# Expert blocks of 32 rows in four column quarters of the array, down products one block behind

### What does this kernel compute?

```python
def routed_experts(x, expert_ids, gates, wg, wu, wd):
    # exact and dropless: the T * TOP_K = 4352 assignments, sorted by expert
    ...
    def run_block(args):
        tok, gate, e = args
        xb = x_pad[tok]
        hdn = jax.nn.silu(xb @ wg[e]) * (xb @ wu[e])
        return (hdn @ wd[e]) * gate[:, None]
```

### Which lines change?

Blocks have 32 rows, at least two an expert. A row of the input is gathered in four quarters of 256 values, one in each quarter of the partitions, and two transposes turn all of them. Gate and up products, and down products, run in four column quarters. The hidden values of a block are one 128 x 128 piece, turned once. The down products of block g are issued after the gate and up products of block g + 1 and its successor's transposes, across the border of experts too; one more call of down closes the stage. The result of a block is stored by four transfers of 32 KB instead of two of 128 KB. ScalarE loads its sigmoid table ahead of the loop, the counts by expert are summed by two scans, GpSimd copies the offsets of the next gather ahead of its release, and y_rows has one block more.

```diff
-BLOCK = 64
-
-
-MAX_BLOCKS = T * TOP_K // BLOCK + N_EXPERTS
+BLOCK = 32
+
+
+MIN_BLOCKS = 2
+MAX_BLOCKS = T * TOP_K // BLOCK + MIN_BLOCKS * N_EXPERTS
+N_IOTA = 256
 N_KEPT = 12
-PACK = 64
+PACK = 128
...
+        xg = sb("xg", [128, 256])
+        xT = sb("xT", [128, 2, 128])
+        sg = sb("sg", [128, 128])
+        hid = sb("hid", [128, 128])
+        hT = sb("hT", [128, 128])
+        y = sb("y", [128, 256])
...
-                        eng.wait_ge(ev("y_made"), done)
+                        eng.wait_ge(ev("y_made"), done + 1)
...
-                for n in range(NT):
-                    src = PT[:, :, :].rearrange("p a b -> p (a b)")[:, 32 * n:32 * n + 32] if n < NT - 1 else PY[:, 0:32]
-                    step(eng.tensor_tensor(carry[:, n + 1, :], carry[:, n, :], src, ALU.add))
-
-                step(eng.tensor_scalar(blocks_f[:, 0, :], carry[:, NT, :], float(BLOCK - 1), None, ALU.add))
+                for h, experts_of in enumerate((slice(0, CUT), slice(CUT, N_EXPERTS))):
+                    n = NT * (experts_of.stop - experts_of.start)
+                    step(eng.tensor_tensor_scan(carry[:, experts_of, :].rearrange("p e n -> p (e n)"), restart[:, experts_of, :].rearrange("p e n -> p (e n)"),
+                                                PTY[:, h, 0:n], 0.0, ALU.mult, ALU.add))
...
-                with eng.Fori(0, total(eng)) as g:
-
-                    for j in range(2):
-                        gate, up = PG[:, j, 0:128], PG[:, j, 128:256]
-                        eng.wait_ge(ev("sigmoid_made"), g * 2 + (j + 1))
-                        eng.tensor_tensor(sg[:, j, :], sg[:, j, :], gate, ALU.mult).then_inc(ev("silu_made"), 1)
-                        eng.wait_ge(ev("silu_made"), g * 2 + (j + 1))
-                        eng.tensor_tensor(hid[:, j, :], sg[:, j, :], up, ALU.mult).then_inc(ev("hid_ready"), 1)
-                        eng.wait_ge(ev("h_turned"), g * 2 + (j + 1))
-                        eng.tensor_copy(hT[:, j, :], PH[:, j, 0:128]).then_inc(ev("hT_kept"), 1)
-                    eng.wait_ge(ev("y_made"), g + 1)
-                    eng.wait_ge(ev("y_out"), g * 32 + 32)
+                def keep_y(g):
+
+                    eng.wait_ge(ev("y_made"), g)
+                    eng.wait_ge(ev("y_out"), g * 64)
                     eng.tensor_copy(y[:, :], PY[:, :]).then_inc(ev("y_kept"), 1)
+
+                n_blocks = total(eng)
+                with eng.Fori(0, n_blocks) as g:
+                    eng.wait_ge(ev("sigmoid_made"), g + 1)
+                    eng.tensor_tensor(sg[:, :], sg[:, :], PG[:, 0, 0:128], ALU.mult).then_inc(ev("silu_made"), 1)
+                    eng.wait_ge(ev("silu_made"), g + 1)
+                    eng.tensor_tensor(hid[:, :], sg[:, :], PG[:, 0, 128:256], ALU.mult).then_inc(ev("hid_ready"), 1)
+                    eng.wait_ge(ev("h_turned"), g + 1)
+                    eng.tensor_copy(hT[:, :], PH[:, 0, 0:128]).then_inc(ev("hT_kept"), 1)
+                    keep_y(g + 1)
+                keep_y(n_blocks + 1)
...
+                eng.preload_act_table_set("sigmoid_and_others")
                 eng.wait_ge(ev("table_ready"), 1)
 
-                with eng.Fori(total(eng), MAX_BLOCKS + 1) as g:
+                def store_y(g):
+
+                    for n in range(4):
+                        eng.dma_start(t["y_rows"][ds(g * BLOCK, BLOCK), 256 * n:256 * n + 256], y[32 * n:32 * n + 32, :]).then_inc(ev("y_out"), 16)
+                    eng.sem_inc(ev("row_blocks"), 16)
+
+                n_blocks = total(eng)
+                with eng.Fori(n_blocks + 1, MAX_BLOCKS + 2) as g:
                     eng.dma_start(t["y_rows"][ds(g * BLOCK, BLOCK), :], zeros[:, :]).then_inc(ev("row_blocks"), 16)
-
                 eng.wait_ge(ev("x_turned"), 1 + 1)
                 eng.copy(xT[:, :, :], PT[:, :, :]).then_inc(ev("xT_kept"), 1)
-                with eng.Fori(0, total(eng)) as g:
-                    eng.wait_ge(ev("g_made"), g + 1)
-                    eng.activation(sg[:, 0, :], PG[:, 0, 0:128], ACT.Sigmoid).then_inc(ev("sigmoid_made"), 1)
+                with eng.Fori(0, n_blocks) as g:
                     eng.wait_ge(ev("gu_made"), g + 1)
-                    eng.activation(sg[:, 1, :], PG[:, 1, 0:128], ACT.Sigmoid).then_inc(ev("sigmoid_made"), 1)
+                    eng.activation(sg[:, :], PG[:, 0, 0:128], ACT.Sigmoid).then_inc(ev("sigmoid_made"), 1)
                     eng.wait_ge(ev("x_turned"), g + 1 + 2)
                     eng.copy(xT[:, :, :], PT[:, :, :]).then_inc(ev("xT_kept"), 1)
                     eng.wait_ge(ev("y_kept"), g + 1 + 1)
-                    for n in range(2):
-                        eng.dma_start(t["y_rows"][ds(g * BLOCK, BLOCK), 512 * n:512 * n + 512], y[64 * n:64 * n + 64, :]).then_inc(ev("y_out"), 16)
-                    eng.sem_inc(ev("row_blocks"), 16)
-                n_blocks = total(eng)
+                    store_y(g)
+                eng.wait_ge(ev("y_kept"), n_blocks + 1 + 1)
+                store_y(n_blocks)
                 eng.wait_ge(ev("xT_kept"), n_blocks + 1)
-                eng.wait_ge(ev("y_out"), n_blocks * 32 + 32)
-                eng.wait_ge(ev("row_blocks"), 16 * (MAX_BLOCKS + 1))
+                eng.wait_ge(ev("y_out"), n_blocks * 64 + 64 + 64)
+                eng.wait_ge(ev("row_blocks"), 16 * (MAX_BLOCKS + 2))
...
-                with eng.Fori(0, n_blocks + 1) as g:
-                    eng.wait_ge(ev("x_turned"), g + 1)
+
+                def gather():
+
+                    eng.sem_inc(ev("gather_begun"), 1)
+                    eng.indirect_dma_start(xg[:, :], None, t["h2"].rearrange("t (q c) -> (t q) c", q=4), bass.IndirectOffsetOnAxis(ap=row[:, 0:1], axis=0)).then_inc(ev("gathered"), 16)
+
+                eng.tensor_copy(row[:, 0:1], rows[:, 0:1]).then_inc(ev("row_ready"), 1)
+                eng.wait_ge(ev("row_ready"), 1)
+                gather()
+                with eng.Fori(1, n_blocks + 1) as g:
+                    eng.wait_ge(ev("gathered"), g * 16)
                     eng.tensor_copy(row[:, 0:1], rows[:, ds(g, 1)]).then_inc(ev("row_ready"), 1)
                     eng.wait_ge(ev("row_ready"), g + 1)
-                    eng.sem_inc(ev("gather_begun"), 1)
-                    eng.indirect_dma_start(xg[:, :], None, t["h2"].rearrange("t (h c) -> (t h) c", h=2), bass.IndirectOffsetOnAxis(ap=row[:, 0:1], axis=0)).then_inc(ev("gathered"), 16)
+                    eng.wait_ge(ev("x_turned"), g + 1)
+                    gather()
...
-                    for k in range(KD // 2):
+                    for k in range(2):
                         ins = eng.transpose(PT[:, k, :], xg[:, 128 * k:128 * k + 128], ident)
                     ins.then_inc(ev("x_turned"), 1)
 
-                def turn_hid(g, j):
-
-                    eng.wait_ge(ev("hid_ready"), g * 2 + (j + 1))
-                    eng.transpose(PH[:, j, 0:128], hid[:, j, :], ident).then_inc(ev("h_turned"), 1)
-
-                def gate_up(p, j):
-
+                def turn_hid(g):
+
+                    eng.wait_ge(ev("hid_ready"), g + 1)
+                    eng.transpose(PH[:, 0, 0:128], hid[:, :], ident).then_inc(ev("h_turned"), 1)
+
+                def gate_up(g, p):
+
+                    eng.wait_ge(ev("xT_kept"), g + 1)
                     for k in range(KD):
-                        x_rows = xT[:, k % 4, 64 * (k // 4):64 * (k // 4) + 64]
-                        for c in range(2):
-                            o = 256 * c + 128 * j
-                            ins = eng.matmul(PG[64 * c:64 * c + 64, j, 0:256].rearrange("p (a b) -> p a b", a=2), x_rows, wgu[p][:, :, k, o:o + 128],
+                        x_rows = xT[:, k % 2, 32 * (k // 2):32 * (k // 2) + 32]
+                        for q in range(4):
+                            ins = eng.matmul(PG[32 * q:32 * q + 32, 0, 0:256].rearrange("p (a b) -> p a b", a=2), x_rows, wgu[p][:, :, k, 128 * q:128 * q + 128],
                                              start=(k == 0), stop=(k == KD - 1))
-                    ins.then_inc(ev("g_made" if j == 0 else "gu_made"), 1)
-
-                def down(p, j, c):
-
-                    for n in range(2):
-                        ins = eng.matmul(PY[64 * n:64 * n + 64, :], hT[:, j, 64 * c:64 * c + 64], wd[p][:, 2 * c + j, 512 * n:512 * n + 512],
-                                         start=(j == 0 and c == 0), stop=(j == 1 and c == 1))
-                    return ins
+                    ins.then_inc(ev("gu_made"), 1)
+
+
+                def down(g, p):
+
+                    eng.wait_ge(ev("hT_kept"), g)
+                    eng.wait_ge(ev("y_kept"), g + 1)
+                    for k in range(KE):
+                        for n in range(4):
+                            ins = eng.matmul(PY[32 * n:32 * n + 32, :], hT[:, 32 * k:32 * k + 32], wd[p][:, k, 256 * n:256 * n + 256],
+                                             start=(k == 0), stop=(k == KE - 1))
+                    ins.then_inc(ev("y_made"), 1)
+
```

(144 more changed lines are left out.)

### What does the profiler show before the change?

The page is one execution under the profiler, slowest core; times in us unless marked ns, Lnnn a source line. Parts: engine busy times, 40 slices in busy tenths (PEclk is TensorE's granted clock), DMA queues, the critical chain, the costliest instruction groups (busy, mean ns, idle before and its releaser), DMA issues. The chain is left out here.

```text
span 3289.4 us, 68115 instructions
## 1 busy us (share of the span) xinstructions
PE 3016.1 (92%) x28667; PEld 1817.9 (55%) x28668; DVE 1407.8 (43%) x3436; ACT 977.0 (30%) x1872; POOL 161.9 (5%) x248
## 2 busy tenths in 40 slices
PE   5998999999999399999998599958999999999998
PEld 2432455454545288888888355535555555555543
DVE  2255466655557355555556244452111122111217
ACT  2456334333434223332333112111222222222215
POOL 0000000000000000000000000000000000000004
PEclk8999999999999799999999699978999999999998
DMA  7631123232322755555552643355786577667658
GB/s 269 214 116 55 49 97 129 104 126 91 122 83 101 224 151 150 150 152 159 158 158 74 182 172 115 115 169 168 290 333 240 185 279 283 239 251 281 236 201 332
DMA packets 373225, 575.73 MB, mean 175 GB/s; under 512 B 31230, under 2 KB 230966, under 8 KB 369944
## 3 DMA queue, kind: packets, MB, share of 16 engines
q1 hardware_dynamic: 340296, 474.06, 42.7%
q0 software_dynamic: 18080, 72.10, 6.3%
q10 hardware_dynamic: 14640, 26.49, 2.7%
HBM read 427.04 MB, written 145.54 MB: 174 GB/s over the span
## 5 line engine op out<-in xcount | busy, mean ns | idle before, releaser
L451 PE MATMUL pj_P<-pj_hT,pj_wc 128*128 128x448 f32 (+2 forms) x1600 | 590.4, 516 | 0.9 <-ACT pj_stage L579 0.9
L2429 PE MATMUL moe_PG<-wgu,moe_xT 128*64 128x256 f32 x5248 | 582.1, 380 | 0.7 <-ACT moe_xT L2327 0.7
L2429 PEld LDWEIGHTS moe_PG<-wgu,moe_xT 128*64 128x64 f32 x5248 | 377.3, 137 | 226.3 <-issue 47.4
L451 PEld LDWEIGHTS pj_P<-pj_hT,pj_wc 128*128 128x128 f32 x1600 | 294.1, 189 | 256.5 <-issue 239.4
L2436 PE MATMUL moe_PTY<-wd,moe_hT 128*64 128x512 f32 x1312 | 317.7, 603 | 0.0
L2330 ACT ACT_TABLE_LOAD x82 | 105.2, 1283 | 484.2 <-issue 484.1
L1916 PE MATMUL merge_PO<-merge_w,merge_mT 128*128 128x512 f32 x544 | 244.4, 608 | 3.5 <-DMA merge_w<-in_w_out 3.5
L1916 PEld LDWEIGHTS merge_PO<-merge_w,merge_mT 128*128 128x128 f32 x544 | 104.6, 195 | 130.2 <-issue 130.2
L2289 DVE TENSOR_TENSOR moe_sg<-moe_sg,moe_PG 128x128 f32<-128x128 f32 x164 | 46.3, 282 | 283.9 <-ACT moe_sg L2330 283.9
L2293 DVE COPY moe_hT<-moe_PH 128x128 f32<-128x128 f32 x164 | 47.8, 291 | 279.9 <-PE moe_PH L2421 279.9
L2436 PEld LDWEIGHTS moe_PTY<-wd,moe_hT 128*64 128x64 f32 x1312 | 81.9, 136 | 120.2 <-issue 86.8
(11 more groups left out here) (384 smaller groups left out, 4274.2 us busy)
## 6 DMA issues: line engine op xcount, KB each, us to landing
wgu<-in_w_gate SPq DMA_DIRECT2D x32, 2048.0 KB, 9.3
wgu<-in_w_up SPq DMA_DIRECT2D x32, 2048.0 KB, 15.0
wd<-in_w_down SPq DMA_DIRECT2D x32, 2048.0 KB, 16.7
re_hkf<-scratch_hk SPq DMA_DIRECT2D x64, 640.0 KB, 8.4
re_rkf<-scratch_rk SPq DMA_DIRECT2D x68, 320.0 KB, 5.0
scratch_hk<-pj_hk SPq DMA_DIRECT2D x16, 1344.0 KB, 5.8
scratch_y_rows<-moe_y ACTq DMA_DIRECT2D x164, 128.0 KB, 5.2
scratch_rk<-pj_rk SPq DMA_DIRECT2D x16, 1120.0 KB, 4.4
```

The source lines that it names most:

```text
L451: ins = eng.matmul(bank[:, 0:wp], wc[:, j, k, :], hT[:, k, k0:k0 + wp], start=(k == 0), stop=(k == KD - 1), skip_group_check=True)
L2429: ins = eng.matmul(PG[64 * c:64 * c + 64, j, 0:256].rearrange("p (a b) -> p a b", a=2), x_rows, wgu[p][:, :, k, o:o + 128], start=(k == 0) ...
```

### What were the times without the change?

| | before |
|---|---|
| median of 3 runs | 3289.81 us (3288.94 to 3295.39) |
| profiled execution, its own time | 3291.22 us |
| its span | 3289.4 us |
| TensorE busy | 3016.1 us (92%) |
| VectorE busy | 1407.8 us (43%) |
| ScalarE busy | 977.0 us (30%) |
| GpSimd busy | 161.9 us (5%) |
| weight loads wgu and wd, issues | 32 each of gate, up and down, 2048 KB each |
| transfers moved, mean | 175 GB/s |

### What did the forecast say?

TensorE was taken to bound the expert blocks: 3290 - 955 + 915 (150 x 6.1) + 5 = 3255 us, about 3245 us with some stretches nearer 5.75 us a block. The range was 3195 to 3390 us.

### Did it help?

New time over old: 1.0198, so slower.

| | before | changed |
|---|---|---|
| median | 3289.38 us (3287.24 to 3295.39, 4 runs) | 3356.28 us (3353.03 to 3356.91, 4 runs) |
| ratio | | 1.0198, 95% interval 1.0181 to 1.0216 |
| span of the profiled execution | 3289.4 us | 3354.7 us |
| TensorE busy | 3016.1 us | 2992.9 us |

The account below looks back on a forecast made before the run.

Parts of the forecast that it names:

- TensorE's work, block by block: Expert blocks: 82 blocks taking about 955 us become about 150 of 5.75 us, 863 us, some 93 us less.
- waits for rows: Block loop: loops through DMA, hidden before, raise the mean period from 5.75 to 6.1 us, 150 blocks taking 915 us.
- quiet stretches: Block loop: some stretches without weight loads run nearer 5.75 us a block, bringing 3255 us to about 3245 us.
- table and zero blocks before the loop: Before the block loop: more zero blocks to store and a wider table cost perhaps 5 us.
- 82 blocks become about 150: Expert blocks: 5,248 rows hold 4,352 assignments; smaller blocks waste half as much, so about 150 blocks of 32 rows.
- Four quarters overlap fully: TensorE's products: four column quarters overlap as two halves did, so half a block takes 5.83 us.
- the saving of one hidden transpose: TensorE's block: one hidden transpose instead of two brings half a block from 5.83 to about 5.75 us.
- The gather loop is 4.5 to 6 us plus 0.5 us for transposes and signals: Gather into its one buffer: half the bytes land in 4.5 to 6 us, plus 0.5 us for transposes and signals.
- 6.1 us as the mean period: Block loop: with weight loads filling the DMA engines, a block takes 6.1 us in the mean, 150 blocks 915 us.
- The strongest way to slower is the store: Result store: still landing after 5.2 us, it makes 7.3 us a block, 3435 us; chance of slower overall 0.31.

### Why the kernel got slower, and where the prediction went wrong

The main cause: the change halves the time in which the next block's rows must arrive, and they don't arrive in half the time. The gather has one buffer. It is issued 1.24 us after the transposes of the block before begin, and lands 5.4 us later at the median while weights are loaded. That makes 6.6 us against TensorE's 6.08 us a block; before, the same loop took 1.76 + 6.3 = 8.1 us, and 11.66 us of TensorE's work hid it. With two landing buffers the kernel fell from 3356.28 to 3290.53 us, level with the 3289.38 us of before. The store of the results, through one buffer too, was the next loop behind it: with y doubled as well the kernel took 3257.91 us. Both loops are long because of the weight loads: with most of that traffic left out and the single buffers kept, the gather landed in 2.8 us, VectorE waited for the store three times, and the kernel took 3260.63 us, while the same cut left the kernel before at 3287.38 us.

The sum, with 82 blocks before and 150 after:

| step | predicted | measured |
|---|---|---|
| TensorE's work, block by block | 150 x 5.75 - 955 = -93 us | 150 x 6.08 - 956 = -44 us |
| waits for rows | (6.1 - 5.75) x 150 = +52 us, less 10 us for quiet stretches | +88 us |
| work at a lower clock after a wait | none | +11 us |
| late starts of gate and up products, 0.7 us instead of 0.26 in 15 blocks | none | +7 us |
| table and zero blocks before the loop | +5 us | +3.3 us |
| after the last block | none | -0.7 us |
| total | -45 us | +65 us, as the profiled spans differ |

The three measured terms +88, +11 and +7 split the (6.79 - 6.08) x 150 = 106 us by which the changed kernel's blocks are longer than an unhindered one. They are sums over its timeline, from the start of each group of TensorE's instructions to the start of the next, less what that takes in an unhindered block. By the profile TensorE sat idle for rows in 74 blocks, 83.0 us in all.

The two steps that failed most are TensorE's own time a block and the hand-over to GpSimd. Both are judged against one block of the kernel before, whose gate and up products start at 2674.34 us and those of its successor at 2686.00 us. Between them TensorE and GpSimd have these rows, but for GpSimd's copy of the offsets:

```profile
2681.35 0.33 PE L2421 MATMUL moe_PH<-moe_const,moe_hid 128*128 128x128 f32 x1
2681.51 0.60 PE L2415 MATMUL moe_PTY<-moe_const,moe_xg 128*128 128x128 f32 x4
2682.11 1.08 PE L2436 MATMUL moe_PTY<-wd,moe_hT 128*64 128x512 f32 x4
2683.12 0.33 PE L2421 MATMUL moe_PH<-moe_const,moe_hid 128*128 128x128 f32 x1
2683.27 0.97 POOL L2377 DMA_INDIRECT moe_xg<-scratch_h,moe_row  x1 [0.81 <-POOL moe_row L2374]
2683.38 2.79 PE L2436 MATMUL moe_PTY<-wd,moe_hT 128*64 128x512 f32 x12
```

- "82 blocks become about 150": right, the trace has 150. Padding did shrink, from 5,248 rows to 4,800.
- "Four quarters overlap fully": nearly. The gate and up products of a block take 3.59 us against 3.5 us for half of the old 7.01. The transposes are half as many a block but took more than half: 0.37 + 0.26 us against 0.51, and the down products took 1.86 against 1.81. So TensorE's own period was 6.08 us and not 5.75. Of the 0.33 us, 0.08 come from the saving of one hidden transpose, which did not exist, as half of an old block already has one only; the rest is these three. The Trainium skill (TensorEngine Tiling (Array Packing), Key Properties) says that changing the tiling mode drains the engine. Half of an old block has two changes between parts and the whole array, a new block four, so these 0.25 us may be such changes; no run isolated that, and the weight load's idle time between transposes and down products is 0.17 us now and was 0.20 us before.
- "The gather loop is 4.5 to 6 us plus 0.5 us for transposes and signals": here the decisive step failed. The landing, 5.4 us, was inside the estimate. The rest of the loop was 1.24 us and not 0.5: 0.4 us of transposes and 0.8 us until GpSimd issues. With 0.5 us the median loop would be 5.9 us, under TensorE's 6.08; with 1.24 us it is 6.6. In the rows of the old trace above the gather is issued 1.76 us after the transposes start and 1.16 us after they end.
- "6.1 us as the mean period": a block takes the longer of TensorE's time and the loop's, so short gathers give nothing back and long ones, up to 8.3 us, count in full. An estimate from the landing of each of 149 gathers of the changed kernel shows what each step is worth. With the prediction's own 5.75 and 0.5 us the mean of the longer of the two is 6.19 us, so the 6.1 us nearly followed from its premises. With TensorE's 6.08 us it is 6.36 us, which would have made the kernel no slower than before: 3290 - 956 + 150 x 6.36 + 3 = 3291 us. With the hand-over's 1.24 us as well it is 6.73 us, 55 us more; measured were 6.79 us. So the hand-over is, by this estimate, what turned an even result into a slower kernel. The estimate takes the landings as they were, and no run shortened the hand-over alone.
- "The strongest way to slower is the store": the wrong loop of the two. The store's issues took 0.32 us each and not 0.49, and VectorE waited for it for 7.6 us in 9 of 131 copies. It showed itself only when the gather no longer held TensorE, and a second y buffer was then worth 33 us.
- An attempt to shorten the loop by copying the gather's offsets earlier left the time at 3357.11 us: that copy runs beside the transposes and was not on the path.

That a gather of half the bytes can take almost the old time is shown by the runs: its median landing went from 6.3 to 5.4 us with the bytes halved, and to 2.8 us with the weight traffic cut and the bytes the same. The Trainium skill (DMA: Bandwidth & Descriptors, Queues, rings and completion order) says that an engine of the DMA serves its queues in turn and finishes a packet of one before it takes up another; by that rule a gather's delay depends on what the other queues hold. The 5.4 and 2.8 us agree with it; the order of the packets is not shown by any run here.

### What carries over to other kernels?

When a block is halved, list every loop that goes through one buffer and a transfer (issue, landing, hand-over, next issue), and hold its length under load against the new block time; with a floor and a spread, take the mean of the longer of the two for each block, not the longer of the two means. Here the gathers landed in 4.65 us in the mean, so the loop's own mean was 4.65 + 1.24 = 5.9 us, below TensorE's 6.08 us, and yet the period was 6.79 us. Measure the hand-over from one block of the old trace, from the release to the next issue. And after one such loop is opened, expect the next: here two buffers for the gather gave 66 of the 98 us, and the second pair the rest.

### What was not expected of the hardware?

After some waits for rows TensorE's granted clock fell for about one block. After 3.41 us of idle time it was 0.79 in the mean of the next 8 us, between its levels of 1.2 and 2.4 GHz (timeline and windows of the changed kernel):

```profile
3181.10 0.44 PE L2450 MATMUL moe_PTY<-moe_const,moe_xg 128*128 128x128 f32 x2 [3.41 <-DMA moe_xg<-scratch_h,moe_row]
3181.47 2.63 PE L2475 MATMUL moe_PTY<-wd,moe_hT 128*32 128x256 f32 x32
...
3184.44 4.39 PE L2464 MATMUL moe_PG<-wgu,moe_xT 128*32 128x256 f32 x64
```

```profile
3181.00:3189.00 8.00, 7.90 (x101) 3.80 (x101) 0.62 (x2) 0.47 (x2) 1.34 (x3) 0.79 1.05 393
3190.00:3198.00 8.00, 8.00 (x132) 4.20 (x128) 1.82 (x6) 0.65 (x2) 2.12 (x3) 1.00 0.43 155
```

The down products took 2.63 us instead of 1.93, and the gate and up products 4.39 instead of 3.66. In the whole block loop this happened after six of TensorE's 74 waits for rows, with 1.81 to 3.41 us of idle time before, and the down products then took 2.63 to 3.60 us, at a granted clock of 0.79 or 0.80 in the mean of the 8 us from the end of the wait; after another wait of 2.55 us (until 2706.34 us) they took 1.93 us, so the length of the wait alone does not decide it. A wait can thus cost more than its own length, here about 11 us in all. With two buffers for the gather and for y no down products of the 150 blocks were slow.

Also, the hand-over from the end of TensorE's transposes to GpSimd's issue took about 0.8 us in nearly every block, with nothing left to do in between.
